# Attention under the key stage of retention, with its projections first, and an output stage in half tiles

## The chip, the cores and the metric

The kernel runs on the eight cores of one Trainium2 chip, each core with its own part of the tokens and no exchange between them. The time is that of the slowest core, in microseconds (us) on the device; the figure quoted is the median of the runs taken.

## The reference, cut to what matters

One encoder layer on a sequence of 4096 tokens and one of 1024, width 1024, float32:

```
h   = rms_norm(x) * (1 + scale) + shift            # shift, scale, gate = silu(c) @ w_ada + b_ada
[q_a k_a v_a g_a | q_r k_r v_r g_r] = h @ w_in     # eight blocks of 512 columns
A   = neighbourhood_attention(q_a, k_a, v_a) * silu(g_a)   # 8 heads of 64, q and k normed per head,
                                                   # window 8 x 16 on a grid 64 wide, learned bias
B   = rms_norm(retention(q_r, k_r, v_r)) * silu(g_r)       # 4 heads of 128, rotary, both directions,
                                                   # chunks of 128 tokens, a state carried over chunks
y   = x + gate * (concat(A, B) @ w_out)
```

Six cores have six tiles of 128 tokens each of the long sequence (some overlap), two have six tiles of the short one. A core computes the output of its own six tiles. For retention it also needs the key-value sums of all other tiles, 26 at most; for attention it needs keys and values of two tiles to either side of its own.

## The kernel before

**Projections in visits.** `w_in` is 16 MB, and only four blocks of it fit at a time, each split in a high and a low part (`w_hi`, `w_lo`, `split_hi` on ScalarE, `split_lo` on VectorE) so that three float32r products make up one float32 product. A *visit* is one tile of tokens against two blocks: `project(v, 0)` and `project(v, 1)`, 24 matmuls of 128x512 each. There are 54 visits in four groups, each with its two blocks:

- A, visits 0 to 31 (26 foreign tiles, then the six own): retention key and value. `rotate` (VectorE), `decay_keys` (ScalarE), `key_values` (TensorE).
- B, visits 32 to 41: attention key and value of ten tiles. `norm_heads` (VectorE, with a power on GpSimd, `head_power`), `turn_heads` (four transposes), `heads_high`, `heads_low`, and stores of keys and values to DRAM (`store_heads`, `store_y1`).
- C, visits 42 to 47: attention query and gate of the six own tiles.
- D, visits 48 to 53: retention query and gate of the own tiles, last tile first. Under it retention itself: `turn_retention`, `score_and_cross`, `intra`, each tile's result stored as `part_d` (`store_part`).

**Then attention**, by itself: 48 head steps on six units of 128 queries (a strip of four rows, 32 columns) with 480 keys each. A head step is `score` (two matmuls), `add_bias` (VectorE, which leaves the row's extreme), `exponentiate` (ScalarE), `turn_probs` (four transposes), `take_probs`; for each two heads `value` (eight matmuls). The bias tables with their mask come through GpSimd (`mask_table`). Queries of a unit (`q_block`, 512 KB), values (`v_strip`, 960 KB), all keys (5 MB) and both tables (1.9 MB each) are loaded from DRAM. `w_out` (4 MB) is loaded and split during this stage.

**Then the output**, six tiles: `load_parts` reads attention, gate and retention of a tile back, `o_square`, `o_mean`, `o_mix` norm and join them, `turn_mix` transposes (eight), `o_high` and `o_low` split, and `project_out` does two halves of 24 matmuls, `finish` gates and adds `x`.

**Order.** Every engine has its own list of instructions, written out by hand, and goes through it in that order; a wait on a semaphore holds up everything behind it on that engine. Loads and stores are nearly all issued by SyncE, from one loop over `w` (the number of the visit whose projection is running), and all go to one DMA queue (q1 in the profile). `load_x` loads a tile for its sum of squares (`square_x`, `mean_x`, `x_power`); `load_xT` loads it transposed for the projection (`high` on ScalarE, `low` on GpSimd). Both are double buffered. `store_bias_tables` copies 3.8 MB of bias tables from DRAM to DRAM, in eight DMAs; it stands in the loop at `w == 9`, inside group A.

In the startup, `add_ada` builds shift and scale from 4 MB each of `w_ada`, while the first two blocks of `w_in` come in; the third part, the gate, is another 4 MB and stands at `w == 3`.

Of the kernel before, what the change touches and what calls it, by code (L numbers as in the profile page):

```python
# [23 lines left out]
F32 = mybir.dt.float32  # L24
# [40 lines left out]
STEPS = UNITS * NH  # L65
# [5 lines left out]
PIECES = 8 * KB  # L71

SPLIT_AT = {v: [] for v in range(VISITS)}
for _p in range(16):
    SPLIT_AT[15 + min(_p, 14)].append(16 + _p)
    SPLIT_AT[B0 + 3 + _p // 3].append(32 + _p)
    SPLIT_AT[C0 + 1 + min(_p // 3, 4)].append(48 + _p)

LOAD_AT = {v: [] for v in range(VISITS)}
for _h in range(4):  # L80
    LOAD_AT[13 + _h // 2].append((2 + _h // 2, _h % 2))
    LOAD_AT[B0 + 1 + _h // 2].append((4 + _h // 2, _h % 2))
    LOAD_AT[C0 + _h // 2].append((6 + _h // 2, _h % 2))


def group(v):
    return "A" if v < B0 else "B" if v < C0 else "C" if v < D0 else "D"


def slot(v):  # L90
    if v < B0:
        return v
    if v < C0:
        return REGION[v - B0]
    return REST + own(v)


def own(v):

    return v - REST if v < B0 else v - C0 if v < D0 else VISITS - 1 - v  # L100


def rope_index(v):
    return v if v < B0 else B0 + v - D0


def y1_stores(v):

    return sum(4 if group(u) == "B" else 1 for u in range(REST, v + 1) if u % 2 == v % 2)
# [7 lines left out]
def build(nc, a, y):  # L117
# [9 lines left out]
    with ExitStack() as ctx:  # L127
# [7 lines left out]
        def at(place, name, shape, dtype=F32):  # L135
# [19 lines left out]
        neg_max, sums, inverse = at(top, "neg_max", [P, 4]), at(top, "sums", [P, 2, NH]), at(top, "inverse", [P, NH])  # L155
# [38 lines left out]
        head_parts = nc.alloc_sbuf_tensor_at("head_parts", [P, 2, 2, NH // 2, P], F32R, offset=x_tok_at)  # L194
# [4 lines left out]
        place = [w0_at[0]]  # L199
        kT = at(place, "kT", [P, NH, KEY_ROWS * W], F32R)  # L200
        e_in_at = place[0]
        tables = [at(place, "table0", [P, NH, KEYS]), None]
        v0_at = place[0]
        within, f_in, kvb_in = at(place, "within", [P, RH, C]), at(place, "f_in", [P, HALF]), at(place, "kvb_in", [P, HALF])
        weighted = at(place, "weighted", [P, HALF])
        assert place[0] <= w1_at[0]
# [10 lines left out]
        place = [v0_at]  # L217
        v_strip = [at(place, "v_strip0", [P, CHUNKS, HALF]), None]
        assert place[0] <= w1_at[0]
        place = [x_at[0]]  # L220
        tables[1] = at(place, "table1", [P, NH, KEYS])
        q_at = place[0]
        q_block = [at(place, f"q_block{j}", [P, 2, NH, P], F32R) for j in range(2)]
        v_strip[1] = at(place, "v_strip1", [P, CHUNKS, HALF])
        biased = [at(place, f"biased{j}", [P, KEYS]) for j in range(3)]

        probs_T = [nc.alloc_sbuf_tensor_at("probs_T0", [P, 2, CHUNKS, P], F32, offset=f_state_at), at(place, "probs_T1", [P, 2, CHUNKS, P])]
        out_T = nc.alloc_sbuf_tensor_at("out_T", [P, HALF], F32, offset=f_state_at + 2 * HALF * 4)
        assert place[0] <= rot_at
        place = [rot_at]  # L230
        probs = at(place, "probs", [P, 4, KEYS])
        na_out = at(place, "na_out", [P, 2, HALF])
        biased.append(at(place, "biased3", [P, KEYS]))
        assert place[0] <= x_end, (place[0], x_end)


        place = [e_in_at]
        mix = at(place, "mix", [P, 2, D])
        inputs = ("na_in", "ag_in", "part_in", "rg_in")
        q_place = [q_at]  # L240
        na_in, ag_in, part_in, rg_in = zip([at(q_place, f"{n}0", [P, HALF]) for n in inputs],
                                           [at(place, f"{n}1", [P, HALF]) for n in inputs])
        assert place[0] <= w1_at[0]
        squared, o_stat = at(place, "squared", [P, HALF]), at(place, "o_stat", [P, 3, RH])
        assert place[0] <= w1_at[0]
        place = [w0_at[0]]
        m_hi, m_lo = at(place, "m_hi", [P, 2, KB, P], F32R), at(place, "m_lo", [P, 2, KB, P], F32R)
        x_in, y_out = at(place, "x_in", [P, 2, D]), at(place, "y_out", [P, 2, D])
        assert place[0] <= e_in_at
# [30 lines left out]
        kT_in, table_in = sem("kT_in"), sems("table_in")  # L280
# [6 lines left out]
        w_out_in, w_out_hi, w_out_lo = sems("w_out_in"), sem("w_out_hi"), sem("w_out_lo")  # L287
# [20 lines left out]
        shifts_at = {B0 - 2: 2, C0 - 1: 4, D0: 6}  # L308

        def turn_bank(t):  # L310

            return 4 if t else 2

        def first_use(v):
            return v in (A0, B0, C0, D0)
# [5 lines left out]
        def _(sp):  # L321
# [5 lines left out]
            def load_x(v):  # L327
                at_least(sp, x_squared, v - 1)
                sp.dma_start(x_tok[:, v % 2], a["x"][slot(v)]).then_inc(x_tok_in[v % 2], 16)
# [31 lines left out]
            for v in range(2):  # L361
                load_x(v)
                load_trig(v)
# [15 lines left out]
            def store_y1(v):  # L379
# [10 lines left out]
                else:  # L390
                    if g == "C":
                        sp.wait_ge(silu_done, v - C0 + 1)
                    else:
                        sp.wait_ge(ret_gated, v - D0 + 1)
# [20 lines left out]
            def load_block(b, half):  # L415
                rows = slice(4 * half, 4 * half + 4)
                if b < 4:

                    sp.wait_ge(ada_added, 3 * KB)
# [5 lines left out]
            def keys_stored(n):  # L425
                for stored in rot_stored:
                    sp.wait_ge(stored, 16 * OWN // 2)
                for j in range(2):
                    sp.wait_ge(y1_stored[j], 16 * OWN // 2)
# [1262 lines left out]
```

## Time and profile before

| | us |
|---|---|
| median of three timed runs | 903.01 |
| lowest and highest of them | 900.85, 906.66 |
| span of the profiled execution, slowest core (3) | 898.5 |
| spans of its eight cores | 889.0 to 898.5 |
| TensorE busy in it | 833.0 |
| VectorE, ScalarE, GpSimd busy | 517.6, 304.8, 267.5 |

The profiled execution carries no time of its own beside the span of its cores; the median stands 4.5 us above the span. The span runs from the first to the last instruction of a core. Busy times of TensorE count a matmul until its modelled end, so they overlap a little.

### The profile page before, as it was taken

The numbers are of one execution on the slowest core, as the hardware profiler recorded it, in microseconds if no ns is written. First come the engines' busy times: TensorE is split into PE (matmuls) and PEld (weight loads), VectorE is DVE, ScalarE is ACT, GpSimd is POOL, SyncE is SP. The second block draws the span as 40 slices with busy tenths as digits, with TensorE's granted clock in tenths as the row PEclk, the third lists the DMA queues.
The fourth block names the chain that finished last, engine by engine and source line by source line (L and its number), as shares of the span: only waits on it lengthen the run. The fifth ranks groups of instructions, "written<-read, shape, count | busy, mean of one in ns | idle before, by whom it ended". The sixth has DMA issues, their size and how long they took to land.

```text
span 898.5 us, 11964 instructions; the slowest of 8 cores (889.0 to 898.5 us)
## 1 busy us (share of the span) xinstructions
PE 833.0 (93%) x4268; PEld 689.2 (77%) x4268; DVE 517.6 (58%) x929; ACT 304.8 (34%) x603; POOL 267.5 (30%) x179
## 2 busy tenths in 40 slices
PE   0798999999999999999999999999998678698998
PEld 0687878887888888888888887887887566577786
DVE  5896375343655654653258845885654544686553
ACT  0523322322333333453223323443312244764110
POOL 1222243231322222221233333442311244552220
PEclk9999999999999999999999999999999789899999
DMA  8994936965322322342674448645564879973651
GB/s 252 337 207 146 294 124 137 220 201 171 127 103 103 102 101 99 139 162 104 190 215 121 122 122 247 191 113 151 186 223 172 248 187 242 248 169 101 212 173 56
DMA packets 82330, 153.18 MB, mean 170 GB/s; under 512 B 28511, under 2 KB 45663, under 8 KB 78047
## 3 DMA queue, kind: packets, MB, share of 16 engines
q1 hardware_dynamic: 80984, 152.34, 56.8%
q8 instruction: 34, 0.56, 0.3%
q10 hardware_dynamic: 1287, 0.08, 0.1%
q14 instruction: 25, 0.20, 0.1%
HBM read 124.03 MB, written 32.29 MB: 174 GB/s over the span
## 4 chain that ended last, share of the span: by engine, by line
PE 69%; DMA 16%; issue 5%; DVE 5%; SPq 2%; ACT 1%; POOL 1%; DVEq 0%; ACTq 0%; POOLq 0%
PE bank L1393 53%; PE bank L1597 5%; DMA q_block<-q_d 5%; PE bank L1398 3%; DMA part_d<-part 3%; DMA ada<-in_ada 2%; DMA xT<-in_xT 2%; DMA x_tok<-in_x 2%; DMA w_raw<-in_w_out 2%; PE bank L1485 2%; PE bank L1554 1%; PE bank L1540 1%; SPq L340 1%; PE bank L1430 1%; DVE bias L1013 1%
## 5 line engine op out<-in xcount | busy, mean ns | idle before, releaser
L1393 PE MATMUL bank<-w_hi,x_hi 128*128 128x512 f32 x864 | 347.4, 402 | 5.3 <-DVE w_lo L999 5.0
L1393 PE MATMUL bank<-w_hi,x_lo 128*128 128x512 f32 x864 | 339.3, 393 | 0.0
L1393 PE MATMUL bank<-w_lo,x_hi 128*128 128x512 f32 x864 | 339.0, 392 | 0.0
L650 POOL TENSOR_TENSOR x_lo<-xT,x_hi 128x1024 fp32r<-128x1024 f32 x54 | 131.8, 2440 | 361.1 <-ACT x_hi L731 361.1
L1393 PEld LDWEIGHTS bank<-w_hi,x_hi 128*128 128x128 f32 x864 | 164.1, 190 | 40.7 <-POOL x_lo L650 5.0
L1393 PEld LDWEIGHTS bank<-w_lo,x_hi 128*128 128x128 f32 x864 | 163.9, 190 | 34.3 <-issue 2.2
L1393 PEld LDWEIGHTS bank<-w_hi,x_lo 128*128 128x128 f32 x864 | 163.6, 189 | 34.6
L1069 DVE SCALAR_TENSOR_TENSOR y<-bank,x_rstd,bias 128x512 f32<-128x512 f32 x108 | 80.5, 747 | 92.1 <-PE bank L1393 81.8
L731 ACT ACTIVATE x_hi<-xT 128x1024 fp32r<-128x1024 f32 x54 | 57.2, 1059 | 109.4 <-PE bank L1393 66.2
L757 ACT ACTIVATE k_dec<-k_rot,expo 128x128 f32<-128x128 f32 x104 | 33.3, 391 | 153.3 <-DVE k_rot L1091 148.9
L700 POOL TENSOR_TENSOR biased<-table,row_mask 128x480 f32<-128x480 f32 x48 | 49.0, 1028 | 50.7 <-ACT probs L846 40.1
L660 POOL TENSOR_TENSOR stat<-stat,minus_half 128x8 f32<-128x8 f32 x16 | 30.6, 1912 | 101.6 <-DVE stat L1125 101.6
L999 DVE SCALAR_TENSOR_TENSOR w_lo<-w_raw,mod,w_hi 128x512 fp32r<-128x512 f32 x48 | 51.6, 1108 | 2.2 <-ACT w_hi L745 0.5
L1202 DVE CUSTOM_DVE_ANT_0 biased<-bank,biased 128x480 f32<-128x480 f32 x48 | 30.7, 654 | 30.6 <-PE bank L1485 30.4
L1485 PE MATMUL bank<-kT,q_block 128*128 128x480 f32 x96 | 35.4, 457 | 13.1 <-DMA q_block<-q_d 13.1
L1013 DVE SCALAR_TENSOR_TENSOR bias<-w_raw,mod,bias 128x512 f32<-128x512 f32 x42 | 46.1, 1099 | 0.9
L846 ACT ACTIVATE probs<-biased,neg_max 128x480 f32<-128x480 f32 x48 | 33.2, 693 | 26.6 <-DVE neg_max L1202 26.3
L1033 DVE TENSOR_SCALAR x_sum<-x_sum 128x1 f32<-128x1 f32 x32 | 4.8, 153 | 64.9 <-ACT x_tok L735 64.9
L1597 PE MATMUL bank<-w_hi,m_hi 128*128 128x512 f32 x96 | 37.9, 394 | 0.0
L1597 PE MATMUL bank<-w_hi,m_lo 128*128 128x512 f32 x96 | 37.4, 390 | 0.0
L1597 PE MATMUL bank<-w_lo,m_hi 128*128 128x512 f32 x96 | 37.4, 389 | 0.0
L655 POOL TENSOR_TENSOR x_rstd<-x_sum,minus_half 128x1 f32<-128x1 f32 x32 | 31.9, 998 | 17.5 <-DVE x_sum L1033 17.5
(136 smaller groups left out, 938.7 us busy)
## 6 DMA issues: line engine op xcount, KB each, us to landing
xT<-in_xT SPq DMA_DIRECT2D x54, 512.0 KB, 4.0
x_tok<-in_x SPq DMA_DIRECT2D x32, 512.0 KB, 4.6
w_raw<-in_w_in SPq DMA_DIRECT2D x12, 1024.0 KB, 9.1
ada<-in_ada SPq DMA_DIRECT2D x9, 1024.0 KB, 13.5
q_block<-q_d SPq DMA_DIRECT2D x12, 512.0 KB, 11.7
v_strip<-v_d SPq DMA_DIRECT2D x6, 960.0 KB, 10.0
kT_d<-head_parts SPq DMA_DIRECT2D x40, 128.0 KB, 2.6
kT<-kT_d SPq DMA_DIRECT2D x4, 1280.0 KB, 9.0
```

Of the source, the lines that this page charges most:

```text
L650: nc.gpsimd.tensor_tensor(x_lo[:, v % 2], xT[:, v % 2], x_hi[:, v % 2].bitcast(F32), ALU.subtract).then_inc(lo_made, 1)
L655: nc.gpsimd.tensor_tensor(x_rstd[:, v:v + 1], x_sum[:, v:v + 1], minus_half[:, 0:1], ALU.pow).then_inc(rstd_made, 1)
L700: nc.gpsimd.tensor_tensor(rows(biased[j % 4][:]), rows(tables[u % 2][:, h]), row_mask[:, u // KINDS].unsqueeze(2).to_broadcast([P, KR, KC] ...
L731: nc.scalar.activation(x_hi[:, v % 2], xT[:, v % 2], ACT.Copy).then_inc(hi_made, 1)
L757: last = nc.scalar.activation(k_dec[:, v % 2, head(h)], k_rot[:, v % 2, head(h)], ACT.Copy, scale=decay_w[:, h, v:v + 1])
L846: nc.scalar.activation(probs[:, j % 4], biased[j % 4][:], ACT.Exp, scale=-1.0, bias=neg_max[:, j % 4:j % 4 + 1], accum_out=sums[:, j // NH ...
L999: V.scalar_tensor_tensor(out=w_lo[b % 4][:, k], in0=raw[:, k], scalar=mod[:, 0, k:k + 1], in1=w_hi[b % 4][:, k].bitcast(F32), op0=ALU.mult ...
L1013: V.scalar_tensor_tensor(out=acc, in0=raw[:, k], scalar=mod[:, 1, k:k + 1], in1=acc, op0=ALU.mult, op1=ALU.add).then_inc(w_shifted, 1)
L1069: V.scalar_tensor_tensor(out=(y1 if n else y0)[:, v % 2], in0=proj_bank(v, n)[:], scalar=x_rstd[:, slot(v):slot(v) + 1], in1=bias[:, b % 4 ...
L1393: last = T.matmul(to, x[:, par, k], wt[b % 4][:, k], start=(k == 0 and j == 0), stop=(k == KB - 1 and j == 2))
L1485: last = T.matmul(bank[j % 4][:, 0:KEYS], q_block[u % 2][:, p, h], keys[:, r0:r0 + KR, c0:c0 + KC], start=(p == 0), stop=(p == 1))
L1597: last = T.matmul(bank[2 * par + n][:], m[:, par, k], wt[2 + n][:, k], start=(k == 0 and j == 0), stop=(k == KB - 1 and j == 2))
```

## The change

- The groups are visited in another order: B (visits 0 to 9), C (10 to 15), A (16 to 47), D (48 to 53). The blocks of `w_in` are laid out to match. Per tile and group the arithmetic is that of before.
- Sums of squares are taken in the order in which tiles are first met (`STAT_SLOTS`).
- Attention is cut in 24 steps of two heads and one unit. From visit 17 on, each visit of A is cut in eight phases: `project` with two of eight k-blocks of a half (six matmuls), then `attend(phase)`, which does one of six kinds of work (turn first head, turn output of the step before, score first head, turn second head, score second head, value). A step takes six phases, so attention runs from visit 17 to 37. Scores use one PSUM bank and transposed probabilities another, where four and two served before.
- Each step loads its own keys (768 KB, shared by two steps), table (480 KB), queries (256 KB) and values (240 KB). The gate of attention is multiplied in per unit on GpSimd (`gate_unit`).
- `store_bias_tables` stands at `w == 4`, now in group B. The blocks for C are loaded at `w == 3` and `4`, those for A at 10 and 11, those for D at 38 and 39. The 4 MB of `w_ada` for the gate come one eighth per visit from visit 19 on.
- In D, `w_out`'s first half is loaded at `w == 48` and split under visits 49 to 52; `load_parts` and `o_square` of the first tiles are done there too. The output goes in twelve half tiles, four first halves, four second halves, then both halves of the last two tiles; the retention of the last own tile runs between the k-blocks of the first three of them. `w_out`'s second half is loaded when the last first-half projection of D is done, and split under the output.

Core of the diff:

```diff
-A0, B0, C0, D0 = 0, SLOTS, SLOTS + len(REGION), SLOTS + len(REGION) + OWN
+B0, C0, A0, D0 = 0, len(REGION), len(REGION) + OWN, len(REGION) + OWN + SLOTS
+PHASES = 8
+SLOT = 6
+SLOTS_OF_STEPS = STEPS + 5
+ATTENDED = A0 + -(-SLOT * SLOTS_OF_STEPS // PHASES)
+GATE_AT = A0 + 3
+OUT_ORDER = [(m, n) for n in range(2) for m in range(4)] + [(m, n) for m in (4, 5) for n in range(2)]
...
 # SyncE
-            for w in range(VISITS + 2):
-                if B0 <= w - 2 < D0:
+            for w in range(VISITS + 1):
+                if 0 <= w - 2 < A0:
                     store_heads(w - 2)
                 if 4 < w + 2 < VISITS:
                     load_xT(w + 2)
-                if 2 < w + 2 < B0:
-                    load_x(w + 2)
+                if STAT_OF.get(w + 2, 0) > 2:
+                    load_x(STAT_OF[w + 2])
...
-                if w == 9:
+                if w == 4:
                     store_bias_tables()
                 if w < VISITS:
                     for b, half in LOAD_AT[w]:
                         load_block(b, half)
...
 # VectorE, first visits
+            norm_heads(0, ())
+            affine(2, 0)
+            affine(2, 1)
+            mean_x(3)
+            norm_heads(1, ())
+            heads_low(0)
+            mean_x(4)
+            norm_heads(2, ())
+            heads_low(1)
+            affine(3, 0)
+            mean_x(5)
+            norm_heads(3, ())
+            affine(3, 1)
+            heads_low(2)
+            heads_low(3)
...
 # ScalarE, in D
+                if D0 + 2 < w < VISITS:
+                    o_square(w - D0 - 3)
+                if D0 < w < VISITS:
+                    take_turned(w - 1 - D0)
...
 # TensorE
+            def attend(phase):
+                t, kind = divmod(phase, SLOT)
+                if kind in (0, 3) and 0 <= t - 2 < STEPS:
+                    turn_probs(2 * (t - 2) + kind // 3)
+                if kind == 1 and 0 <= t - 3 < STEPS:
+                    turn_out(t - 3)
+                if kind in (2, 4) and 0 <= t - 1 < STEPS:
+                    score(2 * (t - 1) + kind // 4)
+                if kind == 5 and 0 <= t - 2 < STEPS:
+                    value(t - 2)
...
+            for w in range(A0 + 1, D0):
+                for e in range(PHASES):
+                    project(w, e // 4, e % 4 * 2, e % 4 * 2 + 2)
+                    attend(PHASES * (w - A0) + e)
+                    if e == 4:
+                        key_values(w - 1)
...
+            for f in range(len(OUT_ORDER)):
+                project_out(f, 0, 2)
+                if f < 3:
+                    turn_mix(f + 1)
...
+                project_out(f, 2, 4)
+                if f == 0:
+                    intra(OWN - 2)
+                project_out(f, 4, 6)
+                if f == 0:
+                    turn_retention(OWN - 1)
+                if f == 1:
+                    score_and_cross(OWN - 1)
+                if f == 2:
+                    intra(OWN - 1)
+                project_out(f, 6, 8)
```

## Rows read from the trace of the kernel before

**Rows 1.** The page: span, busy time by engine, granted clock in 40 slices.

```profile
span 898.5 us, 11964 instructions; the slowest of 8 cores (889.0 to 898.5 us)
...
PE 833.0 (93%) x4268; PEld 689.2 (77%) x4268; DVE 517.6 (58%) x929; ACT 304.8 (34%) x603; POOL 267.5 (30%) x179
...
PEclk9999999999999999999999999999999789899999
```

**Rows 2.** The chain that ended last: start us, length us, what.

```profile
131.87 10.89 PE bank L1393 x48
142.77 0.89 PE bank L1398 x8
...
407.75 0.86 PE bank L1379 x2
...
445.32 10.94 PE bank L1393 x48
456.70 10.91 PE bank L1393 x48
...
632.52 5.46 PE bank L1393 x24
...
638.87 0.89 PE bank L1459 x8
...
865.53 0.87 PE bank L1572 x8
...
878.18 16.35 PE bank L1597 x72
```

**Rows 3.** The same chain: two values (L1554) one head pair apart.

```profile
797.97 1.02 PE bank L1554 x16
800.92 1.02 PE bank L1554 x16
```

**Rows 4.** Timeline of TensorE, same columns: the first projection matmul.

```profile
29.63 0.77 PE L1393 MATMUL bank<-w_hi,x_hi 128*128 128x512 f32 x1 [4.27 <-DVE w_lo L999]
```

**Rows 5.** The same chain: two of its transfers in attention.

```profile
744.93 18.70 DMA w_raw<-in_w_out
...
768.12 18.09 DMA q_block<-q_d
```

**Rows 6.** Windows, behind the table copies: busy us by engine, clock, DMA share, GB/s.

```profile
155.00:160.00 5.00, 5.00 (x25) 4.21 (x25) 2.40 (x5) 1.28 (x4) 0.00 (x0) 1.00 1.01 153
```

**Rows 7.** Groups by line: busy us, mean ns, idle before them.

```profile
L660 POOL TENSOR_TENSOR stat<-stat,minus_half 128x8 f32<-128x8 f32 x16 | 30.6, 1912 | 101.6 <-DVE stat L1125 101.6
...
L735 ACT ACTIVATE x_tok<-x_tok 128x1024 f32<-128x1024 f32 x32 | 33.4, 1044 | 6.5 <-DMA x_tok<-in_x 6.5
...
L1132 DVE TENSOR_TENSOR normed<-y,stat 128x512 f32<-128x512 f32 x16 | 13.2, 827 | 17.1 <-POOL stat L660 17.1
...
L1122 DVE TENSOR_REDUCE stat<-bank 128x8 f32<-128x512 f32 x16 | 11.1, 692 | 10.1 <-ACT bank L778 10.0
```

**Rows 8.** Timeline of VectorE in the startup: second affines of visits 0 and 1.

```profile
74.19 1.41 DVE L1069 SCALAR_TENSOR_TENSOR y<-bank,x_rstd,bias 128x512 f32<-128x512 f32 x2 [1.23 <-ACT bias L749]
```

**Rows 9.** DMA issues: size each, median us from issue to landing.

```profile
x_tok<-in_x SPq DMA_DIRECT2D x32, 512.0 KB, 4.6
w_raw<-in_w_in SPq DMA_DIRECT2D x12, 1024.0 KB, 9.1
...
rg_in<-rg_d SPq DMA_DIRECT2D x6, 256.0 KB, 6.0
```

**Rows 10.** Timelines of SyncE's queue and of ScalarE around the bias table copies.

```profile
145.36 7.50 SPq L372 DMA_DIRECT2D table_d<-bias_d  x8
152.91 3.48 SPq L325 DMA_DIRECT2D xT<-in_xT  x1
...
177.15 1.06 ACT L731 ACTIVATE x_hi<-xT 128x1024 fp32r<-128x1024 f32 x1 [4.37 <-DMA xT<-in_xT]
```

**Rows 11.** Timeline of VectorE in D: the step of the backward state.

```profile
642.08 4.25 DVE L1182 SCALAR_TENSOR_TENSOR b_state<-b_state,expo,kvb_in 128x128 f32<-128x128 f32 x4
```

More of the change, by code:

```diff
@@ L112, in at_least, with finished_unit @@
+def finished_unit(s):
+    i, p, k = step(s)
+    return i * KINDS + k if 0 <= s < STEPS and p == PAIRS - 1 else None
 def at_least(eng, sem, count):
@@ L360, in _ @@
                 load_ada(1, q)
-            for v in range(2):
-                load_x(v)
-                load_trig(v)
+            for m in range(2):
+                load_x(m)
             def store_bias_tables():
@@ L880, in _ @@
-            for w in range(1, VISITS + 1):
+            square_heads(1)
+            square_x(3)
+            heads_high(0)
+            square_heads(2)
+            square_x(4)
+            heads_high(1)
+            high(5)
+            square_heads(3)
+            square_x(5)
+            heads_high(2)
+            heads_high(3)
+            for w in range(5, VISITS + 1):
                 v = w - 1
-                g = group(v) if v < VISITS else None
-                if w - 2 > REST and w - 2 < B0:
+                g, phase = group(v), PHASES * (w - A0)
+                if A0 + REST < w - 2 < D0:
@@ new lines, in _ @@
+            cross_part(OWN - 2)
+            o_low(1)
+            finish_part(OWN - 2)
+            o_mix(2)
+            next_backward(OWN - 2)
+            finish(0)
+            o_low(2)
+            o_mean(3)
+            o_mix(3)
+            for p in range(8, 11):
+                w_out_low(p)
+            weigh(OWN - 1)
+            finish(1)
+            o_low(3)
+            cross_part(OWN - 1)
+            for p in range(11, 14):
+                w_out_low(p)
+            finish_part(OWN - 1)
@@ L1356, in _ @@
+            finish(2)
+            for p in range(14, 16):
+                w_out_low(p)
+            finish(3)
+            o_mean(4)
+            o_mix(4)
+            finish(4)
+            o_low(4)
+            finish(5)
+            o_mean(5)
+            o_mix(5)
+            finish(6)
+            o_low(5)
+            for f in range(7, len(OUT_ORDER)):
+                finish(f)
         @block.tensor
@@ L1486, in score, with turn_probs @@
                                     start=(p == 0), stop=(p == 1))
                 last.then_inc(scored, 1)
+            def turn_probs(j):
+                s = j // 2
+                pe.wait_ge(exped, j + 1)
+                if j == 0:
+                    pe.wait_ge(h_lo_made, A0)
+                if j % 2:
+                    pe.wait_ge(turned_dve, s + 1)
+                else:
+                    at_least(pe, turned_act, s)
+                for c in range(CHUNKS):
+                    last = T.transpose(bank[5][0:CHUNK, c * P:(c + 1) * P], probs[:, j % 4, c * CHUNK:(c + 1) * CHUNK], ident[:])
+                last.then_inc(turned, 1)
@@ L1498, in _ @@
             sum_bias(1)
[L1499 to L1515 removed]
+            for w in range(3, A0 + 1):
+                project(w, 0)
+                if w < 5:
+                    turn_heads(2 * w - 6)
+                else:
+                    turn_heads(w - 1)
```

1191 lines of the change are left out of this document (631 added, 560 removed).

## The prediction

> **What bounds the kernel now.** I read the page first: TensorE is busy 833.0 of 898.5 us, and its clock is full but for the slices around 700 to 820 us [rows 1]. Then the chain that ended last, for what a visit costs on TensorE when it waits for nothing, and then the same chain in D and attention, for what it waits for there. The reader is to see that the kernel is one long TensorE list with two places where it stands still.
>
> TensorE's own work, priced from rows: a visit is 48 matmuls in 10.9 us, `key_values` 0.89, a bias sum 0.86; visits of B and C come every 11.38 us (445.32 to 456.70), so `turn_heads` is 0.46; eight transposes of `turn_mix` are 0.87, so four are 0.44; a half of the output is 16.35 / 3 = 5.45 [rows 2]. A pair of head steps takes 2.95 (797.97 to 800.92), and I let that include the output's one transpose [rows 3]. The sum: 54 x 10.9 = 588.6; 36 x 0.89 = 32.0; 16 x 0.46 = 7.4; D's retention, 6 x (4 x 0.89 + 2 x 0.44) = 26.6; 8 x 0.86 = 6.9; the sums for shift and gate, estimated at 3.5 from bias sums of the same form; attention 24 x 2.95 = 70.8; output 12 x 5.45 = 65.4 and 6 x 0.87 = 5.2. Together **806.4**. The first matmul starts at 29.6 [rows 4], the last ends at 894.5, 4.0 before the end [rows 1, 2]. So 898.5 - 29.6 - 4.0 - 806.4 = **58.5 us of waiting**.
>
> Where it lies: D's second half of its first retention visit starts at 632.5, and its two turns before it take 0.9 [rows 2], so D's retention begins at 631.6. The work up to there is 99 halves, 539.6, and 32.0 + 7.4 + 6.9 + 3.5, 589.4 in all, against 602.0 elapsed: 12.6 us of waiting in the first 632 us, nearly all in startup. The other **46** lie in the last 263 us, in which the chain itself passes through loads of 18.7 and 18.1 us [rows 5]. That is what the change can win. No TensorE work goes away; attention's 70.8 us are moved, not hidden, since TensorE does one thing at a time.
>
> **The change, part by part.** All sums are against the profiled span of 898.5; the median of the timed runs stands 4.5 above it, and I add that at the end.
>
> *The stretch by itself goes: -46.* Attention, its loads and the split of `w_out` no longer stand alone, and the 5 MB key loads leave D's queue.
>
> *Attention inside A.* A visit becomes 10.9 + 0.89 + 8/6 x 2.95 = 15.7 us on TensorE. Over the whole span VectorE is busy 58%, ScalarE 34% and GpSimd 30% [rows 1], and the change adds no work of theirs to speak of, so no engine but TensorE is the bound; what can hurt is order. A score now waits for `add_bias` of the score just before (one bank), two phases or 3.7 us away, and at the start of a visit VectorE first does `affine`, `rotate`, `affine`, about 4 us. I followed the six kinds of phase through the three alignments of step and visit: each link is met with 0 to 2 us to spare. So zero is the low end; a miss of 1 us in each of 21 visits is the high one. I take 6. Transfers are 2.9 MB in 15.7 us, 185 GB/s, with a visit of slack each. The page's 153 GB/s at a full queue [rows 6] is that of the table copies alone.
>
> *B first: the startup chain.* This is the term that decides. In A a visit of startup asks of its tile only `rotate`. In B the turn on TensorE waits for a norm: reduce 0.69, power on GpSimd 1.91, multiply 0.83 [rows 7], with their hops 3.8 us. Worse, SyncE does `store_heads(w - 2)` ahead of `load_x` and `load_xT`, and that store waits for `heads_low`, which stands behind the next tile's norm on VectorE. So each tile's load waits for the norm of an earlier one:
> - The startup is as before up to the second pair of `affine` at 74.2 us [rows 8]. `norm_heads(0)` ends at about 79.3, just when TensorE has done `project(3, 0)`; `norm_heads(1)` at 84.9, `heads_low(0)` at 85.6. Then four stores are issued, some 0.4 us each, `load_x(4)` at 87.4 lands 4.6 later [rows 9], `square_x` 1.04 and its read [rows 7], and `mean_x(4)`, which stands ahead of `norm_heads(2)`, is done at 93.4. That norm ends at 97.3; TensorE wanted it at 91.1: 6 us.
> - `heads_low(1)` at 98.1 releases `load_xT(5)` at 99.9 and `load_x(5)`; with landing, square and norm, `norm_heads(3)` ends at 111.4, wanted at 103.2: 8 us.
> - Visits 5 and 6 cost 2 and 3 more, while VectorE catches up with `shift`, `split_lo` and the exponents, now put there.
>
> *The table copies at visit 4.* Before, SyncE issued the eight at 145.4; the tile load issued right behind them landed only at 177.1, when ScalarE had waited 4.4 us for it [rows 10], and the queue was full at 153 GB/s all the time [rows 6]. So 3.84 MB of table hold the queue for about 29 us, and what is issued later on that queue lands later. In A this cost nothing: the visits whose tiles were loaded already ran on meanwhile. In B they are issued at about 115.5, followed by 2 MB of `w_in`, 8 us by its landing [rows 9]. Behind both stand the stores of visit 3 (`affine(5, 1)` waits for one, `heads_high(5)` for the other) and the load of tile 7. They land at 153 to 156 instead of 130; with `high` and `low` TensorE can start visit 7 at 159. It has work until 140: **19 us**, and 4 more until the norm behind it has caught up. Together startup and B wait 8.7 (what the first 74 us had) + 19.8 + 23.3 = 51.8, against 12.6 in the same stretch of work before. The bounds: nothing, if the copies were to interleave with later transfers, and 37 + 4 us, if nothing of the queue's time were covered. I take 50 for the stretch, **+37.4**.
>
> The Trainium skill's page DMA: Bandwidth & Descriptors (Queues, rings and completion order) says that descriptors on a ring are consumed in order, and that all DMAs of SyncE share one row of rings. By that the 19 us stand; the trace agrees, the load behind the tables took 24 us, where a tile of the same size has a median of 4.6 [rows 9].
>
> *D.* ScalarE now does `o_square(m)` ahead of `take_turned`. It waits for `load_parts(m)`, which SyncE issues only behind `load_backward`, which waits for the backward state, 4.25 us of VectorE [rows 11], done some 6 us into the visit, 9.5 when VectorE is late. Three parts of 256 KB land 6.0 later [rows 9]; the turned query is then ready at 15 to 18 us into a visit in which TensorE wants it at 12.7. In three visits that is 2, 5 and 5 us. In exchange the part stores lose their 5 MB of company. The range is 0 to 18; I take 9.
>
> *Output.* TensorE has about 30 us before the second half of `w_out` is needed. Its 2 MB are issued behind `store_part` of the fifth tile, about 7 us in, and the residual of the first half tile behind them; `finish(0)` waits for that and holds `o_low(2)` and `o_mix(3)` on VectorE. Bounds 0 and 12, by an 18.7 us landing as the chain has it [rows 5]; I take 4. Group C's start and the change to A: 1.
>
> **Sum:** 898.5 - 46 + 37.4 + 6 + 9 + 4 + 1 = **909.9**, and with 4.5 on top **914 us**, 1.2% slower.
>
> **The rivals.**
> 1. *The startup's queue does not hold* (the other side, faster). If the stores and the load behind the tables land within the visit or so of slack, B runs as in the trace of before, at 11.38 us a visit, and the 23.3 us of tables go: 914 - 23 = 891. If the norm chain is shorter by half too, 881. It decides from the point where the queue's 37 us are covered by work: TensorE has some 22. For it: before, copies at 145 us stopped no one. Against: nothing in A waited for a store, and here two buffers and two stores do. I name 886, between 874 and 893.
> 2. *No change*: tables and norms cost as I say, but A, D and output flow nearly without a wait, 2, 2 and 1 us for my 6, 9 and 4: 914 - 14 = 900. For it: each link, taken by itself, is met or missed by little. Against: D's `o_square` waits for a transfer whatever else is early.
> 3. *A falls behind by a link in each phase.* Then a visit is not 15.7 but 17 to 18: 21 x 2 = 42 more, against my 6: 950. Against it: the links have slack by rows. For it: one bank for scores, one for turned probabilities, where the trace has four and two.
> 4. *The change doesn't do what it says*: if attention's pieces wait for one another and only fill the holes of others, the 46 us come back as waits of A; that is number 3 at the size of 46, inside its price.
>
> **How the numbers follow.** A measurement of this kernel can tell about 1% from no change (runs of before lie within 900.85 to 906.66). My forecast, 905 to 930, has 0.38; rival 1 0.28; rival 2 0.22; rival 3 with 4 0.12. Faster by over 1% (below 894) is rival 1 and a little of 2: 0.30. Within 1%, 894 to 912, takes most of rival 2 and the lower part of the forecast: 0.24. Slower is the rest, 0.46. The range runs from the middle of rival 1 to where the third begins: 880 to 940; the likeliest case alone is 905 to 930.
>
> **What would show it.** In the profile after: a row of the copies (`table_d`) at 110 to 120 us, and TensorE idle for 15 to 20 us behind it, released by `x_lo` or `y`, at visit 7; two waits of 5 to 8 us before it, released by `normed`. Visits of A with attention at 15.7 to 16.1 us at a clock of 1.00, those without at 11.8. In D `rqT` or `rkT` late, after `squared`. No transfer on the chain between 170 us and D. I am wrong if visits of B come at 11.4 from the start, or if a visit of A takes over 17.

## The result, and the profile after

The changed kernel takes 957.66 us (median of 5 runs; 953.86 the lowest), the kernel before 903.01. The ratio is 1.060, with an interval of 1.054 to 1.065: 6% slower. My forecast was 914, range 880 to 940, so the sign was the likeliest one and the size was wrong. Times here and below are medians of all runs; the ratios leave out runs in which one die was disturbed and ran at a lower clock, which leaves e7 without a ratio.

The page after answers to [rows 1]; its slices are 23.9 us wide:

```profile
span 955.6 us, 12227 instructions; the slowest of 8 cores (944.1 to 955.6 us)
...
PE 848.7 (89%) x4268; PEld 692.4 (72%) x4268; DVE 528.8 (55%) x965; ACT 305.0 (32%) x620; POOL 264.6 (28%) x179
...
PE   0798473899997999998999999999999999989898
...
PEclk9999796899998999999999999999999999999899
```

TensorE has the same 4268 matmuls. Its holes have moved from attention's stretch to the first eight slices, and there the clock falls as well. I divide the span at four instructions and take medians over the eight cores. "Waiting" is the time that passed less the priced work:

| stretch | work, by the prediction's prices | after | waiting | forecast |
|---|---|---|---|---|
| first matmul (29.3) to the first bias sum for A (282.6) | 192.4 | 253.3 | 60.9 | 50 |
| from there to D's first turn | 467.6 | 501.3 | 33.7 | 7 |
| D's first turn to the last matmul | 146.5 | 162.4 | 15.9 | 13 |

So "waiting" holds slower matmuls too. By the gaps between its instructions TensorE stood idle for 43.9, 20.1 and 9.7 us in the three stretches; the other 17.0, 13.6 and 6.2 us are work that took longer than its price. The same holds for the prediction's 58.5 us of waiting before, in which core 3 stood idle for 35.4.

The middle stretch is the great miss. First, TensorE's waits in B (start, length, what; in brackets the idle time before it and what ended it):

```profile
100.69 1.11 PE L1619 MATMUL bank<-ident,normed 128*128 128x128 f32 x4 [5.42 <-DVE normed L1269]
...
115.97 1.11 PE L1619 MATMUL bank<-ident,normed 128*128 128x128 f32 x4 [7.69 <-DVE normed L1269]
...
142.37 1.11 PE L1619 MATMUL bank<-ident,normed 128*128 128x128 f32 x4 [5.34 <-DVE normed L1269]
...
169.25 0.80 PE L1579 MATMUL bank<-w_hi,x_hi 128*128 128x512 f32 x1 [18.04 <-POOL x_lo L737]
169.84 0.63 PE L1579 MATMUL bank<-w_lo,x_hi 128*128 128x512 f32 x1
```

These are the turns of tiles 2, 3 and 5 and the start of visit 7, the waits forecast: 5.4 and 7.7 for 6 and 8, none at tile 4 and 5.3 at tile 5 for 2 and 3, then 18.0 for 19. But the last was to end at 159 us and ended at 169. SyncE's queue shows why; its rows answer to [rows 10], and the length is how long the issues themselves took:

```profile
121.84 11.76 SPq L406 DMA_DIRECT2D table_d<-bias_d  x8
133.69 4.85 SPq L462 DMA_DIRECT2D w_raw<-in_w_in  x2
138.59 4.96 SPq L423 DMA_DIRECT2D v_d<-y  x4
143.59 13.72 SPq L439 DMA_DIRECT2D kT_d<-head_parts  x4
157.36 1.79 SPq L360 DMA_DIRECT2D xT<-in_xT  x1
```

The load of tile 7 takes 8.3 us to land, for a median of 5.1, but above all it is issued only at 157.4: SyncE was issuing without a pause from 121.8 on, and the four stores ahead of it took 13.7 us to issue, which took 2.5 at 117 us. Also a matmul takes 0.63 us behind each of these waits for 0.39 in A: in slices 5, 7 and 8 the granted clock is 0.7, 0.6 and 0.8 on average, between its two levels of 1.2 and 2.4 GHz, and in each of them TensorE had stood idle. That adds time which no wait shows.

In A, by groups, from 285 to 787 us:

```profile
L1674 PE MATMUL bank<-kT,q_step 128*128 128x480 f32 x96 | 30.1, 395 | 10.8 <-DVE neg_max L1340 10.8
L1688 PE MATMUL bank<-ident,probs 128*120 128x128 f32 x192 | 29.3, 275 | 7.0 <-ACT probs L940 6.2 <-DVE probs_T L1347 0.8
```

The score waits for `neg_max` of the score before, seven times in 21 visits, 1.5 us each on average. VectorE and GpSimd just before such a wait:

```profile
349.45 0.69 DVE L1225 TENSOR_TENSOR rope_products<-y,trig 128x512 f32<-128x512 f32 x1
350.06 2.61 DVE L1227 TENSOR_TENSOR rope_products<-y,trig 128x256 f32<-128x256 f32 x1
352.60 0.41 DVE L1228 TENSOR_TENSOR rope_products<-y,trig 128x256 f32<-128x256 f32 x1
...
354.32 0.65 DVE L1340 CUSTOM_DVE_ANT_0 biased<-bank,biased 128x480 f32<-128x480 f32 x1
```

```profile
349.56 2.84 POOL L737 TENSOR_TENSOR x_lo<-xT,x_hi 128x1024 fp32r<-128x1024 f32 x1 [4.77 <-ACT x_hi L836]
```

Two products of the same form, one of 2.61 us and one of 0.41; the long one ends 0.3 us after GpSimd's `x_lo`. Before the change the mean of its line, over 38, was 0.42. Of all 114 products of this core, the 84 with nothing of GpSimd's beside them took 0.69 us at most; 13 of the other 30 took over 1 us. The second A row's 6.2 us are one wait, at the start of attention:

```profile
285.95 6.57 SPq L545 DMA_DIRECT2D table<-table_d  x2
...
295.49 6.14 SPq L445 DMA_DIRECT2D q_d<-head_parts  x8
```

```profile
303.76 1.28 ACT L869 ACTIVATE k_dec<-k_rot,expo 128x128 f32<-128x128 f32 x4 [9.14 <-DMA q_d<-head_parts]
305.05 1.28 ACT L940 ACT_TABLE_LOAD   x1
306.35 0.69 ACT L940 ACTIVATE probs<-biased,neg_max 128x480 f32<-128x480 f32 x1
```

`k_dec` of the first tile of A overlays the heads of C, so it waits for their last store, and the first exponential stands behind it. The store is issued at 295.5, behind the second of two table loads, which waited 5.7 us for GpSimd.

### The profile page after: what moved, and what is told of

It is laid out like the page before. It is cut to its first block, busy times and chain, and to the rows that moved or that the text cites. A ratio compares the mean times of both kernels' runs of the same rounds, so it can differ in the third digit from the quotient of the medians.

```text
span 955.6 us, 12227 instructions; the slowest of 8 cores (944.1 to 955.6 us)
## 1 busy us (share of the span) xinstructions
PE 848.7 (89%) x4268; PEld 692.4 (72%) x4268; DVE 528.8 (55%) x965; ACT 305.0 (32%) x620; POOL 264.6 (28%) x179
## 4 chain that ended last, share of the span: by engine, by line
PE 60%; DVE 12%; DMA 8%; SPq 8%; issue 7%; POOL 3%; ACT 2%; DVEq 0%; POOLq 0%; ACTq 0%
PE bank L1579 41%; PE bank L1742 6%; DMA xT<-in_xT 4%; PE bank L1585 4%; PE bank L1700 2%; SPq L439 2%; PE bank L1674 2%; DVE rope_products L1227 2%; PE bank L1688 2%; DVE y L1206 2%; DVE rope_products L1225 1%; DVE bias L1150 1%; SPq L406 1%; DVE y L1126 1%; POOL stat L748 1%
## 5 line engine op out<-in xcount | busy, mean ns | idle before, releaser
L1579 PE MATMUL bank<-w_hi,x_hi 128*128 128x512 f32 x864 | 360.9, 418 | 24.2 <-POOL x_lo L737 19.0
L1579 PE MATMUL bank<-w_lo,x_hi 128*128 128x512 f32 x864 | 342.8, 397 | 0.0
L737 POOL TENSOR_TENSOR x_lo<-xT,x_hi 128x1024 fp32r<-128x1024 f32 x54 | 135.5, 2509 | 358.8 <-ACT x_hi L836 346.9
L759 POOL TENSOR_TENSOR biased<-table,row_mask 128x480 f32<-128x480 f32 x48 | 54.2, 1135 | 82.1 <-ACT probs L940 67.9
L748 POOL TENSOR_TENSOR stat<-stat,minus_half 128x8 f32<-128x8 f32 x16 | 30.7, 1919 | 80.7 <-DVE stat L1264 80.7
L1136 DVE SCALAR_TENSOR_TENSOR w_lo<-w_raw,mod,w_hi 128x512 fp32r<-128x512 f32 x48 | 38.6, 840 | 20.1 <-ACT w_hi L851 19.2
L1230 DVE TENSOR_TENSOR k_rot<-rope_products 128x512 f32<-128x512 f32 x38 | 45.7, 1202 | 1.3
L1347 DVE COPY probs_T<-bank 120x512 f32<-120x512 f32 x24 | 16.5, 686 | 44.5 <-PE bank L1688 44.5
L1674 PE MATMUL bank<-kT,q_step 128*128 128x480 f32 x96 | 30.1, 395 | 10.8 <-DVE neg_max L1340 10.8
L841 ACT ACTIVATE x_tok<-x_tok 128x1024 f32<-128x1024 f32 x32 | 33.5, 1048 | 15.4 <-DMA x_tok<-in_x 15.4
```

Of the source, the lines that this page charges most:

```text
L737: nc.gpsimd.tensor_tensor(x_lo[:, v % 2], xT[:, v % 2], x_hi[:, v % 2].bitcast(F32), ALU.subtract).then_inc(lo_made, 1)
L748: nc.gpsimd.tensor_tensor(stat[:, 2], stat[:, 1], minus_half[:], ALU.pow).then_inc(h_rstd, 1)
L759: nc.gpsimd.tensor_tensor(rows(biased[j % 4][:]), rows(table[s % 2][:, h]), row_mask[:, step(s)[0]].unsqueeze(2).to_broadcast([P, KR, KC]) ...
L841: nc.scalar.activation(x_tok[:, m % 2], x_tok[:, m % 2], ACT.Square, accum_out=x_sum[:, s:s + 1]).then_inc(x_squared, 1)
L1136: V.scalar_tensor_tensor(out=w_lo[b % 4][:, k], in0=raw[:, k], scalar=mod[:, 0, k:k + 1], in1=w_hi[b % 4][:, k].bitcast(F32), op0=ALU.mult ...
L1230: V.tensor_tensor(k_rot[:, v % 2], rp[:, 0], rp[:, 1], ALU.add).then_inc(rotated, 1)
```

## The experiments

The stretches are read as above, from the starts of the same instructions; medians over cores, in us. "A at" is the start of the first bias sum for A.

| kernel | A at | A to D | D to output | output | ratio to before, interval |
|---|---|---|---|---|---|
| after | 282.6 | 501.3 | 80.1 | 82.3 | 1.060, 1.054 to 1.065 |
| e1 copies spread | 255.9 | 501.0 | 80.0 | 82.7 | 1.036, 1.028 to 1.045 |
| e2 copies by GpSimd | 279.9 | 500.3 | 80.3 | 82.9 | 1.061, 1.056 to 1.066 |
| e3 loads first | 269.4 | 500.4 | 80.5 | 82.2 | 1.049, 1.042 to 1.057 |
| e4 = e1 + e3 | 243.3 | 501.0 | 79.8 | 81.0 | 1.019, 1.012 to 1.025 |
| e5 on e4 | 241 to 245, 256 to 261 | 518.4 | 78.9 | 80.8 | 1.049, 1.034 to 1.064 |
| e6 on e4 | 242 to 246, 257 to 262 | 500.1 | 79.5 | 83.2 | 1.031, 1.021 to 1.040 |
| e8 on e4 | 242 to 246, 253 to 261 | 501.8 | 88.2 | 84.8 | 1.049, 1.033 to 1.065 |
| e7 on e4 | 243.8 | 493.1 | 79.3 | 82 | none |
| e9 on e7 | 242.3 | 480.8 | 80.7 | 82.7 | 0.998, 0.994 to 1.001 |
| e10 on e7 | 244.8 | 487.9 | 80.3 | 82.8 | 1.005, 1.001 to 1.008 |
| e11 = e9 + e10 | 244.6 | 474.9 | 80.9 | 82.9 | 0.994, 0.989 to 0.999 |
| e12 on e11 | 243.7 | 473.6 | 79.5 | 82.1 | 0.992, 0.987 to 0.998 |
| e13 on e12 | 252.2 | 473.6 | 79.9 | 82.3 | 0.999, 0.994 to 1.004 |
| e14 on e12 | 244.6 | 473.6 | 80.2 | 83.3 | 0.990, 0.984 to 0.995 |

Where two figures stand under "A at", the second is that of four cores whose granted clock was 0.82 to 0.88 from 100 to 300 us. The ratios of e5, e6 and e8 hold that too, so I read these edits from the stretch in which each lies.

**Startup.** Each copy by itself:

```diff
-                if w == 4:
-                    store_bias_tables()
+                if 6 <= w < 6 + KINDS * STRIP_ROWS:
+                    store_bias_tables(w - 6)
```

> The eight copies into the bias tables are issued one in each of the visits 6 to 13, in place of all eight at visit 4; nothing else differs. Theory (the copies hold SyncE's queue and all behind them lands late): in the changed kernel TensorE waits 18.0 us for x_lo of tile 7 and 1.3 after it; a single copy is about 3.7 us of queue in a visit of 11.3, so this wait goes, and 936 to 942 us are left of 957.7. Rival (visit 7 waits for the norm chain and the stores, which are late without the copies too): not under 950. Rival (the copies are cheap where they are, and spread out they delay something in each of eight visits): 957 or more.

Measured: 932.6 us, and A begins 26.7 us earlier. The wait at visit 7 is gone; the waits for norms stay, 4.0, 6.9 and 2.0 where after has 5.4, 7.7 and 5.3. The waits at and behind visit 7 that the expectation names were 19.3 us. Over the whole stretch TensorE stands idle for some 22 us less than in after, and the other 4 to 5 us are work at a higher clock. A copy now lands in 5.3 us for 18.8.

The same copies on a queue of GpSimd's:

```diff
-                sp.dma_start(table_d[...
+                pool.dma_start(table_d[...
```

> The same eight copies, all together and at the same place as in the changed kernel, but issued by GpSimd on a queue of its own. Theory of order in the queue: loads of SyncE pass the copies, the 18.0 us at visit 7 go down to 0 to 4, and the time is 938 to 944 us; the delay of GpSimd itself by eight issues costs at most 3 of it. Rival of traffic (the 3.84 MB fill the 16 DMA engines whoever issues them, so the loads beside them take twice as long): the w_in block, the stores and the tile behind them still need some 25 us, and 6 to 12 us of wait stay, 944 to 952. Rival that GpSimd's issues hold its powers and its lower halves of tiles back by as much as SyncE was: 955 or more.

Measured: 957.6, no gain. GpSimd issued the eight in 4.65 us and went on. It did so at 114.5, 7 us earlier than SyncE in after, so the long wait now stands at visit 6. TensorE there, the load of tile 6 on the chain of work, SyncE's queue behind it, and the core from 115 to 137 us (busy time by engine, clock, DMA share, GB/s):

```profile
150.73 0.80 PE L1578 MATMUL bank<-w_hi,x_hi 128*128 128x512 f32 x1 [20.82 <-POOL x_lo L725]
```

```profile
120.40 26.77 DMA xT<-in_xT
```

```profile
126.13 8.84 SPq L452 DMA_DIRECT2D w_raw<-in_w_in  x2
135.03 6.21 SPq L413 DMA_DIRECT2D v_d<-y  x4
141.28 9.94 SPq L429 DMA_DIRECT2D kT_d<-head_parts  x4
151.25 1.54 SPq L360 DMA_DIRECT2D xT<-in_xT  x1
```

```profile
115.00:137.00 22.00, 14.60 (x56) 11.70 (x56) 6.99 (x12) 1.32 (x2) 6.23 (x9) 0.81 0.98 163
```

The load of tile 6 had no copy ahead of it in its own queue, was issued at 120.4, and still took 26.8 us to land. The 16 DMA engines are 98% busy at 163 GB/s, as in [rows 6], whoever issued the copies, and SyncE's issues stall as before. So the order in SyncE's queue, on which I had put the 19 us, isn't what costs; the copies' load on the engines is. The section Queues, rings and completion order of the Trainium skill's page DMA: Bandwidth & Descriptors, which I cited for the order, says too that each DMA engine takes turns between the queues that have work; by that SyncE's loads would have passed at part speed, and the run shows that this helps nothing here, as the 26.8 us say.

The loads ahead of the heads' stores:

```diff
-                if 0 <= w - 2 < A0:
-                    store_heads(w - 2)
                 if 4 < w + 2 < VISITS:
                     load_xT(w + 2)
...
+                if 0 <= w - 2 < A0:
+                    store_heads(w - 2)
```

> SyncE issues the loads of the next tile (xT and x) ahead of the stores of the heads, in every visit; the copies stay at visit 4. Theory (each tile's load waits for the norm of an earlier tile): the waits of 5.4, 7.7 and 5.3 us at the turns of tiles 2, 3 and 5 fall to 0 to 2 each; but what is won there only brings visit 7 nearer to the copies, which are released by the same chain, so the sum is 8 to 14 us less, 944 to 950. Rival (VectorE's own list sets the norms, not the loads): the three waits stay within 1 us, 955 to 958.

Measured: 946.7, A 13.2 us earlier. On the slowest core one norm wait of 3.0 us is left of three, and the wait at visit 7 is still there, 18.9 us, ended at 151.6 for 169.3. That core's clock was 0.82 from 100 to 300 us; on the six cores at 0.91 or more the norm waits are 5 to 9 us in all, for 13 to 20 in after, and visit 7 waits 17.6 to 23.8. Theory right: part of what is won brings visit 7 nearer to the copies.

> Both edits together: copies spread over visits 6 to 13, and loads ahead of the heads' stores. If the two costs are separate, their gains add up: 957.7 less some 19 and some 12, 924 to 930 us, and TensorE waits under 30 us up to visit 16, for 62.7 in the changed kernel. If one hides behind the other, it is no better than the better of the two by more than 4 us.

Measured: 920.4, or 916.6 by the runs that the ratio takes. A begins 39.3 us earlier, for 26.7 + 13.2: two separate costs.

**The copies' place**, with e12's other edits (below):

> As the best kernel so far (e12_both_paired), but with the eight copies together again, at visit 12, behind the loads of w_in, so that only tiles and stores of C stand beside them. Theory of traffic wherever it stands (the 3.84 MB fill the 16 DMA engines for some 25 to 29 us, and SyncE's own issues stall): the load of tile 15 and the heads' stores come 6 to 15 us late, TensorE waits for x_lo or normed in visits 14 to 16, and A begins at 250 to 258 us instead of 241 to 247. Rival (it was the 2 MB of w_in and the stores in the same stretch that made the copies cost): A begins at 241 to 248, no wait over 2 us.

Measured: 898.6 and A at 252.2 for 243.7:

```profile
228.89 0.80 PE L1583 MATMUL bank<-w_hi,x_hi 128*128 128x512 f32 x1 [2.73 <-POOL x_lo L739]
...
239.17 0.69 PE L1623 MATMUL bank<-ident,normed 128*128 128x128 f32 x2 [3.20 <-DVE normed L1273]
```

So in one heap they cost 8.5 us even where little else moves, and three times that at visit 4, with `w_in` and four stores of each kind beside them. The traffic of the copies costs by itself; that their neighbours make up the rest is likely but not shown alone, since visits 4 and 12 may also differ in slack.

**A.** The bias before the rotation:

```diff
                 affine(v, 0)
+                if A0 < w < D0:
+                    attend(phase)
...
-                    for e in range(PHASES - 1):
+                    for e in range(1, PHASES - 1):
```

> On top of both startup edits (920.4 us), VectorE's attention work of phase 0 of a visit of A stands ahead of rotate and the second affine, not behind them. Theory (the score of phase 2 waits, with its one bank, for an add_bias that stands behind 5 us of rotate): the 11.7 us that TensorE waits for neg_max in A fall to 0 to 2, and 908 to 913 us are left. Rival (the wait only moves: key_values in phase 4 now waits for the decayed keys, since rotate begins 3 us later): the waits in A stay at 9 or more in sum, 918 to 923.

Measured: A to D is 17 us longer by the medians, and longer on every core. On one with a clock of 0.985, by groups, then VectorE and TensorE at 406 us:

```profile
L1677 PE MATMUL bank<-kT,q_step 128*128 128x480 f32 x96 | 30.1, 396 | 16.0 <-DVE neg_max L1341 16.0
...
L1703 PE MATMUL bank<-probs_T,v_step 120*64 120x128 f32 x384 | 26.3, 278 | 7.2 <-issue 7.2
```

```profile
406.28 0.29 DVE L1362 TENSOR_TENSOR na_out<-bank,inverse 128x128 f32<-128x128 f32 x1 [6.76 <-DMA na_d<-na_out]
```

```profile
407.20 1.17 PE L1677 MATMUL bank<-kT,q_step 128*128 128x480 f32 x2 [6.06 <-DVE neg_max L1341]
```

Theory false: the waits that it names go, and worse ones come. The five waits of 1.5 us that e4 has on one core are gone; the 16.0 us are four others, of 2.3 to 6.1 us. Each comes right behind `scale_out`, in which VectorE waits for the store of a unit: 5.3 and 6.8 us here at 387 and 406 us. In e4 `scale_out` waits too, 3.7 to 5.4 us, but TensorE waits behind it only twice, 2.4 us in all. Besides, `take_probs`, which waits for TensorE (3.1 us at 395), can now stand ahead of `rotate`. What each has of the 17 us was not tried by itself. It made me look at the length of what stands in the list, not at its order.

> On top of both startup edits (920.4 us), TensorE does four block rows of a projection, twelve matmuls, and then the attention work of two phases, in place of six matmuls and one phase: half as many changes between the projection's form of matmul and attention's. Theory (each change costs about 0.1 us, six matmuls take 1.47 for 1.36 behind another form, some 0.5 us in a visit): 3 to 5 us less, 915 to 917. Rival (the changes cost nothing, and two pieces of attention in a row wait for each other's hops on ScalarE and VectorE): 924 or more.

```diff
-                    project(w, e // 4, e % 4 * 2, e % 4 * 2 + 2)
+                    if e % 2 == 0:
+                        project(w, e // 4, e % 4 * 2, e % 4 * 2 + 4)
```

Measured: A to D 500.1 for 501.0. Neither theory; with the waits still there it tells little, so it was tried again in e12.

The last store of the heads, in visit 16:

```diff
-                if 0 <= w - 2 < A0:
+                if 0 <= w - 2 < A0 - 1:
                     store_heads(w - 2)
...
                 for t in slots_in(w):
+                    if t == 1:
+                        store_heads(A0 - 1)
```

> On top of both startup edits (920.4 us), the last store of the heads is issued ahead of the second slot's loads in visit 16, not in visit 17. Theory (ScalarE's first decay_keys waits for that store, which stands on SyncE behind a table load that waits for GpSimd; behind it the first exponentials and TensorE's turn of the probabilities are late by 6.3 us): 913 to 916. Rival (the first loads of attention, some 3 MB, are late all the same, and the wait moves to them): 918 to 921.

Measured: A to D 493.1, 7.9 less. The wait, 5.4 to 7.8 us in e4, is gone on all cores. Theory right.

GpSimd's `x_lo` away from the rotation, by a later upper half on ScalarE:

```diff
-                if w + 1 < VISITS:
+                if w + 1 < VISITS and g != "A":
                     high(w + 1)
                 if g == "A":
...
                     attend(phase + 1)
+                    if w + 1 < VISITS:
+                        high(w + 1)
```

> On top of the startup edits and the heads' store (A to D 491 to 494 us, 897 to 913 over the cores), ScalarE makes the upper half of the next tile behind decay_keys in A, so that GpSimd's x_lo no longer runs beside VectorE's rotate. Seen before it: in each visit one of the four rope products takes 2.6 to 2.8 us instead of 0.4 to 0.7 and ends with GpSimd's x_lo, and add_bias stands behind it. Theory (that stall makes the score wait for neg_max, 1.5 us in every third visit): the rope rows fall back to means of 0.4 and 0.7 us, neg_max holds TensorE 4 us or less instead of some 11, and A to D takes 485 to 488. Rival (GpSimd then stalls another of VectorE's operations, or the tile comes too late for the next visit): A to D 491 or more.

Measured: A to D 480.8, 12.3 less, and the time is 0.998 of before. Groups of A in e7 (one core), then in e9:

```profile
L1233 DVE TENSOR_TENSOR k_rot<-rope_products 128x512 f32<-128x512 f32 x33 | 41.5, 1259 | 1.1
```

```profile
L1235 DVE TENSOR_TENSOR k_rot<-rope_products 128x512 f32<-128x512 f32 x33 | 22.8, 692 | 1.1
...
L1679 PE MATMUL bank<-kT,q_step 128*128 128x480 f32 x96 | 29.6, 390 | 4.2 <-DVE neg_max L1345 4.2
```

The mean is 692 ns again, and TensorE waits 3.0 to 5.1 us for `neg_max` where e7 has 10.0 to 11.5. Theory right, and more than I had expected of it. Not all of the 12.3 us is the collision: some 7 are waits for `neg_max`, 3.0 are short waits (`out_T`, `probs_T`, `value`) that go too, the rest is faster work. The edit also takes `high`, 1.1 us, out of the way of ScalarE's decayed keys and exponentials, and no run parts the two. The section SBUF: two separate sides of the Trainium skill's page SBUF — State Buffer says that a VectorE operation with two SBUF inputs and a GpSimd operation that reads SBUF exclude each other for the whole instruction; the trace agrees, the product that took 0.42 us alone took 2.61 beside `x_lo`.

The unit's store and gate half ahead of the slot's loads (the same lines go from behind them):

```diff
                 for t in slots_in(w):
+                    u = finished_unit(t - 5)
+                    if u is not None:
+                        store_unit(u)
+                        if u + 1 < UNITS:
+                            load_gate_half(u + 1)
```

> On top of the same three edits, SyncE does the store of a finished unit and the load of the next gate half ahead of the loads of its slot, not behind a table load that waits for GpSimd. Seen before it: VectorE's scale_out of a new unit waits 4.2 us for the store of the unit two before, and TensorE then 1.0 us for a score. Theory (these waits, at four units, make 4 to 6 us of A): A to D 486 to 489 for 491 to 494. Rival (they are covered but for the 1 us): 490 to 493.

Measured: A to D 487.9 for 493.1. Theory right.

> Both edits together, five in all on the changed kernel. If each gives what it says, A to D takes 481 to 486 us and the time is 890 to 897, at or under the kernel before (903). If the one moves the wait to the other's place, it is within 2 us of the better of the two.

Measured: A to D 474.9, as the sum of the two says (493.1 - 12.3 - 5.2 = 475.6), and 0.994 of before. TensorE waits for nothing in A.

> As the last, with TensorE's projections in pieces of twelve matmuls and two phases of attention behind each, half as many changes of form. With the waits gone the cost of the changes is what differs: at 0.1 us for each, A to D is 3 to 4 us shorter than in the last. If attention's pieces, now in pairs, wait for each other, it is longer.

Measured: 473.6 on all eight cores, again without a wait in A:

```profile
L1679 PE MATMUL bank<-kT,q_step 128*128 128x480 f32 x96 | 29.0, 384 | 0.0
...
L1693 PE MATMUL bank<-ident,probs 128*120 128x128 f32 x192 | 28.7, 272 | 0.0
```

As e11 has no wait there either, the 1.3 us between them are work. Half of the changes of form give 1.3 us, so all of them cost some 2.6 by estimate, not the 6 to 10 that my expectation of e6 comes to: a theory that fell. The other 6.0 us above 467.6 are work, this rest and my pricing.

**D.**

```diff
-                if D0 + 2 < w < VISITS:
-                    o_square(w - D0 - 3)
                 if D0 < w < VISITS:
                     take_turned(w - 1 - D0)
                     if w == VISITS - 1:
                         o_high(0)
                     begin_part(w - 1 - D0)
+                if D0 + 2 < w < VISITS:
+                    o_square(w - D0 - 3)
```

> On top of both startup edits (920.4 us), ScalarE in D takes the turned query and key and begins the part ahead of o_square, which waits for three loads. Theory of the prediction (o_square holds take_turned back): the 6 us that TensorE waits for rqT in D go, and with what follows from them 912 to 916 us are left. Rival (the mean and the mix come later in exchange, and the first turn_mix or m_lo in the output waits for them): the waits of the output grow by the same amount, 919 to 923.

Measured: D to output 88.2 for 79.8. TensorE in D, first e4, then e8:

```profile
L1644 PE MATMUL bank<-rqT,rkT 128*128 128x128 f32 x40 | 5.5, 280 | 6.5 <-ACT rqT L926 6.5
```

```profile
L1644 PE MATMUL bank<-rqT,rkT 128*128 128x128 f32 x40 | 5.3, 274 | 0.0
L1661 PE MATMUL bank<-rv_odd,weighted 128*128 128x128 f32 x16 | 3.1, 358 | 3.1 <-DVE weighted L1304 3.1
L1661 PE MATMUL bank<-rv_even,weighted 128*128 128x128 f32 x16 | 3.1, 358 | 5.0 <-DVE weighted L1304 5.0
```

The wait that I had forecast goes, and a larger one comes: VectorE's mean waits for the square, and the next tile's `weigh` stands behind the mean.

> As the best kernel so far (e12_both_paired), but ScalarE in D takes the turned query and key first, then o_square, then begins the part. Theory (o_square costs by holding back rqT, 6.5 us of waits, and must only stay ahead of begin_part so that the mean comes in time): first turn of D to output 72 to 76 us instead of 77 to 83. Rival (VectorE's weigh stands behind the part and the mean, whichever of them waits for the loads): the waits for rqT turn into waits for weighted, and the stretch is 79 us or more, as it was 87 with o_square last.

Measured: D to output 80.2 for 79.5. The rival: no wait for `rqT`, 2.2 to 5.7 us for `weighted` over the cores. In all it is as fast as e12, 890.0 us, 1.0% under before. e11, e12 and e14 beat both kernels, by intervals that lie below 1, if by 1% or less for the kernel before.

## Why the prediction was wrong, by its steps

- **The stretch by itself goes, 46 us.** Right. With the edits of e12 the same order of groups is faster than before, and A waits for nothing.
- **B's norm chain, 19 us.** Right in place and size: 18.4 us (5.4, 7.7, none and 5.3) for 19 (6, 8, 2 and 3). The order of SyncE's list that I named was the cause of most of it (e3, -13.2; e4 keeps 4.4 us of one wait).
- **The table copies, 19 + 4 us.** The place, the tile and the engine that waits were right, the size short (e1, -26.7), the mechanism half wrong. What fell is the sentence that the load waits its turn in SyncE's queue: on a queue of their own the copies cost as much (e2). They fill the DMA engines, and SyncE's own issues stall, so that tile 7 was asked for only at 157.4, when it was to have landed at 153 to 156. The "153 GB/s all the time" was read from a row of 5 us, too: from 170 to 177 us the trace of before shows 285 GB/s. The whole stretch came to 60.9 us for my 50, and of these TensorE stood idle for 43.9. The sum had no term for the work behind a wait, which runs at the lower clock: 17.0 us over its price, of which e4, with 13.3 us idle, keeps 8.3.
- **Attention in A, 6 us.** This is the step that failed. It says "each link is met with 0 to 2 us to spare", by VectorE's "about 4 us" for `affine`, `rotate`, `affine`, durations of a trace in which 112 of the 114 products ran with nothing of GpSimd's beside them. In the changed order `x_lo` does, and the same list takes 5.6 (348.7 to 354.3). Measured, 33.7 us in all: `high` and `x_lo` where they stood 12.3 (e9), some 7 of it by the late `neg_max`; the start of attention 7.9 (e7), which I had at 1 with "the change to A", the units' stores 5.2 to 5.9 (e10, e11), which I had not followed, changes of form 1.3 for half of them (e12), rest 6. My own sign of being wrong, a visit of A over 17 us, was met: eight of the visits 18 to 35 take 17.5 to 20.0.
- **D and output, 13 us.** 15.9, of which 9.7 idle: 4.6 to 6.7 for `rqT`, 2.0 to 4.2 for `m_lo`, the rest slower work. On the slowest core the waits for `rqT` were 1.5, 2.6 and 2.0 us for my 2, 5 and 5, by the mechanism named. e8 and e14 show that they can't be had back by ScalarE's order alone.
- **Rivals.** Number 3, at 0.12, had the size of A nearly right: visits 18 to 35 take 17.0 us each (315.8 to 621.9 on the slowest core), where I named 17 to 18. But its cause was one bank for the scores, and the bank only passes on the delay of VectorE. Rival 1 needed the startup to be cheap, and it wasn't; rival 2 needed A, D and output to flow, and they took 49.6 us beyond their priced work for its 5.

Set against 909.9 for the span: startup +11, A +27, D and output +3, and the slowest core, 955.6, lies 5 us above that sum of medians.

## What to carry to other kernels

When work is put beside other work, check the price of each operation that shares something with its new neighbour: here VectorE's with two inputs in SBUF beside GpSimd's, which the trace of before had priced alone. The bulk copy cost the same on either queue, and 26.7 us less once spread over eight visits. Before moving a step that waits, look at what stands behind it: of three orders tried to free a wait (e5, e8, e14) none gained, while those that removed the long operation or the late store did (e7, e9, e10).

## What the runs showed of the hardware

- A VectorE product of two SBUF operands: 0.42 us alone, 2.61 beside a GpSimd subtraction of 2.84 us. `add_bias` (one PSUM operand, a custom form) kept its 0.65 us: 16 of 48 ran beside GpSimd in after and 35 of 48 before, 0.66 at most.
- DRAM to DRAM copies of 3.84 MB kept the 16 DMA engines 98% busy at 163 GB/s, and SyncE's issues behind them stalled: four stores took 13.7 us to issue for 2.5, also (9.9) when the copies came from GpSimd.
- Half as many changes between the projection's and attention's form of matmul took 1.3 us off A, so all of them cost some 2.6 by estimate.
- With no wait on TensorE a stretch of 473.6 us was equal on eight cores within 0.1 us (e12); with waits the same stretch spread over 4.5 us (499.4 to 503.9 in after).
- The load of a 512 KB tile, issued while the copies ran on another queue, took 26.8 us to land, for a median of 4.9 in that kernel (e2).
